# Later bias loads, a gate row written in 64-byte rows, and a last tile normalised and stored in pieces

## What was changed

There are four parts. (1) SyncE writes the bias scratch only once the four products of the burst (`BURST`, line 735) are done, and VectorE no longer waits for the bias when it writes the sink column; the identity load is issued after a few other loads. (2) The gate vector is laid out so that its scratch row is written as 128 rows of 64 bytes rather than in 4-byte elements. (3) The last tile's second half is added to the residual in two parts, its squares are summed around the mean of its first half by three ScalarE operations, the variance is put together from them by small operations, and the scaling is done in five. (4) The last tile is stored by SyncE's queue in pieces of 512, 256 and 256 KB. The other tiles' scaling is listed as three rows (`FO`, `FP`, `FP`) in place of one. The model that orders the work is given rows for the new operations, and none for the bias loads.

```diff
+LAST_DVE = [("NA",), ("EC", 0), ("NB",), ("NE",), ("EC", 1), ("ND",), ("LA",), ("LB",), ("LC",), ("LD",), ("LE",)]
+LAST_ACT = [("SA",), ("SB",), ("SC",), ("RT",)]
+LAST = {row[0] for row in LAST_DVE + LAST_ACT}
...
             e.wait_ge(s_ebv, 1)
+            e.wait_ge(s_unit, unit[BURST[-1]] + 1)
             e.dma_start(out=bass.AP(bsc_d, 0, [[QB * LB, 16], [LB, QB], [1, LB]]),
                         in_=bass.AP(Eb, 0, [[LB, 16], [0, QB], [1, LB]])).then_inc(d_bs, 16)
             e.wait_ge(d_bs, 16)
@@ -562,8 +582,7 @@
                 e.dma_start(out=A(bias, (h // 4) * KS, [[1, KW]], (h % 4) * QB, QB),
                             in_=bass.AP(bsc_d, h * QB * LB + QB - 1, [[LB - 1, QB], [1, KW]])).then_inc(d_bias, 16)
             e.wait_ge(s_gate, 1)
-            e.dma_start(out=bass.AP(gsc_d, 0, [[1, 128], [128, 16]]), in_=gateT[:, :],
-                        allow_slow_non_contiguous=True).then_inc(d_gs, 16)
+            e.dma_start(out=bass.AP(gsc_d, 0, [[16, 128], [1, 16]]), in_=gateT[:, :]).then_inc(d_gs, 16)
...
+            for n, lo, w in ((3, 0, 1024), (5, 1024, 512), (6, 1536, 512)):
+                e.wait_ge(s_lout, n)
+                e.dma_start(out=out_d.ap()[7 * 128:8 * 128, lo:lo + w], in_=tile_at(7, lo, w)).then_inc(d_last, 16)
             for i in range(4):
-                e.wait_ge(d_out[i], 32)
+                e.wait_ge(d_out[i], 16 if i == 3 else 32)
+            e.wait_ge(d_last, 48)
...
-            e.dma_start(out=identb[:, :], in_=id_d.ap()).then_inc(d_id, 16)
...
             ada_load(4)
             x_load(2)
+            e.dma_start(out=identb[:, :], in_=id_d.ap()).then_inc(d_id, 16)
...
-            for t8 in range(8):
+            for t8 in range(7):
...
+                elif kind == "RT":
+                    e.wait_ge(s_lsq, 3)
+                    e.wait_ge(s_lstat, 9)
+                    e.activation(out=l_sd[:, :], in_=l_sq[:, 2:3], func=AF.Sqrt, scale=1.0 / D, bias=l_bias[:, :]
+                                 ).then_inc(s_lrt, 1)
...
                 if j == 12:
-                    e.wait_ge(d_bias, 256)
                     e.tensor_copy(out=A(bias, KW, [[KS, 4]]), in_=cpk[:, C_SK:C_SK + 4]).then_inc(s_b32, 1)
...
+                elif kind in ("SA", "SB", "SC"):
+                    k = ("SA", "SB", "SC").index(kind)
+                    lo, w = ((0, 1024), (1024, 512), (1536, 512))[k]
+                    e.wait_ge(s_lstat, 1)
+                    e.wait_ge(s_ea, 15 + k)
+                    e.wait_ge(s_sq, 7)
+                    e.activation(out=rows(sq4, lo, w), in_=tile_at(7, lo, w), func=AF.Square, bias=l_negc[:, :],
+                                 accum_out=l_sq[:, k:k + 1]).then_inc(s_lsq, 1)
...
                                            in1=rows(lng_bc, 0, D), op0=ALU.add, op1=ALU.mult).then_inc(s_og, 1)
+                elif kind == "FP":
+                    t8, hf = row[1] // 2, row[1] % 2
+                    i2, lo = t8 % 2, hf * 1024
                     e.wait_ge(s_og, 4 * t8 + 2)
-                    for hf in range(2):
-                        lo = hf * 1024
-                        e.scalar_tensor_tensor(out=tile_at(t8, lo, 1024), in0=tile_at(t8, lo, 1024),
-                                               scalar=sd[:, i2:i2 + 1], in1=rows(lnb_bc, lo, 1024), op0=ALU.mult,
-                                               op1=ALU.add).then_inc(s_og, 1)
+                    e.scalar_tensor_tensor(out=tile_at(t8, lo, 1024), in0=tile_at(t8, lo, 1024),
+                                           scalar=sd[:, i2:i2 + 1], in1=rows(lnb_bc, lo, 1024), op0=ALU.mult,
+                                           op1=ALU.add).then_inc(s_og, 1)
+                elif kind == "NA":
+                    e.wait_ge(s_ea, 15)
+                    e.tensor_scalar(out=l_negc[:, :], in0=rsum[:, 1, 0:1], scalar1=-1.0 / 1024.0, scalar2=None,
+                                    op0=ALU.mult).then_inc(s_lstat, 1)
+                elif kind == "EC":
+                    k = row[1]
+                    lo = 1024 + k * 512
+                    e.wait_ge(s_em, 31 + k)
+                    e.scalar_tensor_tensor(out=tile_at(7, lo, 512), in0=tile_at(7, lo, 512), scalar=float(ALPHA),
+                                           in1=rows(tg_sb[1], k * 512, 512), op0=ALU.mult, op1=ALU.add,
+                                           accum_out=l_sum[:, k:k + 1]).then_inc(s_ea, 1)
+                elif kind == "NB":
+                    e.wait_ge(s_ea, 16)
+                    e.tensor_tensor(out=l_r[:, :], in0=rsum[:, 1, 0:1], in1=l_sum[:, 0:1], op=ALU.add).then_inc(s_lstat, 1)
+                    e.wait_ge(s_lstat, 2)
+                    e.scalar_tensor_tensor(out=l_h[:, :], in0=l_negc[:, :], scalar=float(D), in1=l_r[:, :], op0=ALU.mult,
+                                           op1=ALU.add).then_inc(s_lstat, 1)
+                elif kind == "NE":
+                    e.wait_ge(s_lsq, 2)
+                    e.scalar_tensor_tensor(out=l_e[:, :], in0=l_sq[:, 0:1], scalar=l_sq[:, 1:2], in1=pinv[:, :], op0=ALU.add,
+                                           op1=ALU.mult).then_inc(s_lstat, 1)
+                    e.wait_ge(s_lstat, 4)
+                    e.tensor_scalar(out=l_ep[:, :], in0=l_e[:, :], scalar1=EPS, scalar2=None, op0=ALU.add
+                                    ).then_inc(s_lstat, 1)
+                elif kind == "ND":
+                    e.wait_ge(s_ea, 17)
+                    e.wait_ge(s_lstat, 5)
+                    e.scalar_tensor_tensor(out=l_mean[:, :], in0=l_r[:, :], scalar=l_sum[:, 1:2], in1=minv[:, :], op0=ALU.add,
+                                           op1=ALU.mult).then_inc(s_lstat, 1)
+                    e.scalar_tensor_tensor(out=l_nd[:, :], in0=l_h[:, :], scalar=l_sum[:, 1:2], in1=minv[:, :], op0=ALU.add,
+                                           op1=ALU.mult).then_inc(s_lstat, 1)
+                    e.wait_ge(s_pinv, 1)
+                    e.scalar_tensor_tensor(out=l_dn[:, :], in0=l_h[:, :], scalar=l_sum[:, 1:2], in1=pinv[:, :], op0=ALU.add,
+                                           op1=ALU.mult).then_inc(s_lstat, 1)
+                    e.wait_ge(s_lstat, 8)
+                    e.scalar_tensor_tensor(out=l_bias[:, :], in0=l_nd[:, :], scalar=l_dn[:, :], in1=l_ep[:, :], op0=ALU.mult,
+                                           op1=ALU.add).then_inc(s_lstat, 1)
+                elif kind in ("LA", "LC"):
+                    lo = 0 if kind == "LA" else 1024
+                    e.wait_ge(s_lstat, 6)
+                    e.wait_ge(s_lsq, 1 if kind == "LA" else 3)
+                    e.scalar_tensor_tensor(out=tile_at(7, lo, 1024), in0=tile_at(7, lo, 1024), scalar=l_mean[:, :],
+                                           in1=rows(lng_bc, lo, 1024), op0=ALU.add, op1=ALU.mult).then_inc(s_lout, 1)
+                elif kind in ("LB", "LD", "LE"):
+                    lo, w = dict(LB=(0, 1024), LD=(1024, 512), LE=(1536, 512))[kind]
+                    if kind == "LB":
+                        e.wait_ge(s_lrt, 1)
+                        e.reciprocal(out=l_sd[:, :], in_=l_sd[:, :]).then_inc(s_lout, 1)
+                    e.wait_ge(s_lout, 2 if kind == "LB" else 4)
+                    e.scalar_tensor_tensor(out=tile_at(7, lo, w), in0=tile_at(7, lo, w), scalar=l_sd[:, :],
+                                           in1=rows(lnb_bc, lo, w), op0=ALU.mult, op1=ALU.add).then_inc(s_lout, 1)
...
-            cols = np.r_[2 * D + (j - 16) * 256:2 * D + (j - 15) * 256]
+            cols = np.concatenate([2 * D + np.arange(128) * 16 + 2 * (j - 16) + h for h in range(2)])
-    cp[:, C_BG:C_BG + 16] = np.asarray(b_ada, f)[0, 2 * D:].reshape(16, 128).T
+    cp[:, C_BG:C_BG + 16] = np.asarray(b_ada, f)[0, 2 * D:].reshape(128, 16)
```

More of the change, by code:

```diff
@@ L70 @@
 ACT_US = dict(unit=0.5, V=0.4, Gs=0.2, c0=1.14, BP=0.75, E1=1.5, H=0.72, E2=1.3, EV=0.91, LT=1.03, MU=0.55, SD=1.2,
-              Z=0.75, SQ=2.4)
+              Z=0.75, SQ=2.4, SA=1.3, SB=0.9, SC=0.9, RT=0.25)
 DVE_US = dict(glu=0.6, gsa=0.18, gsb=0.17, MX=0.74, NM=0.14, DN=0.15, RD=0.1, Y=0.34, VA=0.6, VB=0.6,
-              TS=0.6, TM=0.6, W=0.75, mred=0.1, tap=1.2, half=0.65, EM=0.67, EA=1.25, NMN=0.25, FO=5.4)
+              TS=0.6, TM=0.6, W=0.75, mred=0.1, tap=1.2, half=0.65, EM=0.67, EA=1.25, NMN=0.25, FO=2.5, FP=1.25,
+              EC=0.65, NA=0.2, NB=0.4, NE=0.4, ND=0.8, LA=1.2, LB=1.4, LC=1.2, LD=0.65, LE=0.65)
 TABLE_US, HOP, STEP, MB_US, X_US = 1.28, 0.35, 0.18, 3.1, 1.6
-TABLE = dict(Gs="exp", Gb="exp", E1="exp", A="silu", C="silu", Z="silu", SD="ln", SQ="sqrt")
+TABLE = dict(Gs="exp", Gb="exp", E1="exp", A="silu", C="silu", Z="silu", SD="ln", SQ="sqrt", SA="sqrt", SB="sqrt", SC="sqrt", RT="sqrt")
 def stage_order():
@@ L208, in needs @@
         if k == "xt":
-            return [("pe", units[-1])] if n == 0 else [("PW", 7 if n in (1, 4) else 15)] + ([("FO", n - 4)] if n > 4 else [])
```

(29 more changed lines are left out.)

## The program it belongs to

```python
def banded_sink_attention(q, k, v, rel_bias, sinks):
    # blocks of 128 queries, each over 256 keys; 16 query heads, 4 key/value heads
    ...
    bias = rel_bias.astype(f32)[t5_bucket(jnp.maximum(dist, 0))]
    ...
    scores = jnp.where(valid[None, :, None, None], scores + bias, jnp.finfo(f32).min)
    ...
def reference(x, c, w_ada, b_ada, w_in, rel_bias, sinks, conv_w, conv_b, conv_ln_g,
              conv_ln_b, w_pw, b_pw, w_out, ln_g, ln_b):
    c_act = jax.nn.silu(c)
    for l in range(DEPTH):
        mod = (c_act @ w_ada[l] + b_ada[l])[:, None, :]
        shift, scale, gate = jnp.split(mod, 3, axis=-1)
        h = x * (1.0 + scale) + shift
        proj = h @ w_in[l]
        q, k, v, g_attn, glu_a, glu_b, g_conv = jnp.split(proj, SPLIT_POINTS, axis=-1)
        y_attn = banded_sink_attention(q, k, v, rel_bias, sinks[l]) * jax.nn.silu(g_attn)
        y_conv = conformer_conv(glu_a, glu_b, conv_w[l], conv_b[l], conv_ln_g[l], conv_ln_b[l],
                                w_pw[l], b_pw[l]) * jax.nn.silu(g_conv)
        y = jnp.concatenate([y_attn, y_conv], axis=-1) @ w_out[l]
        x = layer_norm(ALPHA * x + gate * y, ln_g[l], ln_b[l])
    return x
```

## Where the time went without the edit

| what | before |
|---|---|
| median of 3 runs | 684.93 us (684.87 to 686.43) |
| profiled execution, its own time | 685.32 us |
| its span, slowest core (core 2) | 683.8 us |
| all cores | 679.7 to 683.8 us |
| busy in the span: TensorE / VectorE / ScalarE | 533.2 / 486.6 / 307.5 us |
| DMA share and rate, 120 to 142 us | 1.01, 188 GB/s |
| DMA share, 185 to 190 us, and 190 to 195 us | 1.01, then 0.28 |
| TensorE busy, 175 to 200 us | 24.9 of 25 us |
| SyncE issuing the 16 bias loads, from 39.05 us | 8.80 us |
| GpSimd issuing two 512 KB loads of `wout` | 173.59 us |
| GpSimd issuing the identity load, ahead of the first chunk | 0.69 us |
| last output matmul ends (modelled) | 664.4 us |

### Its profile

One profiled execution on the slowest core, in us unless ns is written; L12 is line 12 of the kernel. 1 busy time (PEld: TensorE's weight loads), 2 busy tenths in 40 slices (PEclk: granted clock), 3 DMA queues, 4 the chain that ended last, 5 costly groups with the idle time before them and its releaser, 6 DMA issues.

```text
span 683.8 us, 11342 instructions; the slowest of 8 cores (679.7 to 683.8 us)
## 1 busy us (share of the span) xinstructions
PE 533.2 (78%) x3691; PEld 268.0 (39%) x3746; DVE 486.6 (71%) x741; ACT 307.5 (45%) x683; POOL 53.9 (8%) x95
## 2 busy tenths in 40 slices
PE   0111115289999999999999999999986999999980
PEld 0111112145444448554455545444432444444430
DVE  1000000069999978999999999999998888567773
ACT  1111101136312158636997988999577045012111
POOL 2211112101000100000000000000210000000000
PEclk9999999579999999999999999999997999999995
DMA  8999999999953874338369645377999940355422
GB/s 141 191 189 191 191 187 188 190 244 173 169 96 63 129 119 64 61 62 125 62 103 158 101 82 90 59 121 97 74 169 227 203 130 12 134 163 184 124 88 96
DMA packets 21784, 89.76 MB, mean 131 GB/s; under 512 B 4288, under 2 KB 5472, under 8 KB 14944
## 3 DMA queue, kind: packets, MB, share of 16 engines
q0 software_dynamic: 13712, 76.58, 62.6%
q1 hardware_dynamic: 8016, 12.46, 6.9%
HBM read 139.00 MB, written 8.79 MB: 216 GB/s over the span
## 4 chain that ended last, share of the span: by engine, by line
PE 56%; DMA 20%; issue 8%; ACT 8%; DVE 5%; POOL 0%; DVEq 0%; ACTq 0%; POOLq 0%
PE psf L691 33%; PE psf L872 15%; DMA wb<-wada 14%; DMA wres<-wslabs 3%; DVE vT L1104 2%; DMA wb<-wslabs 2%; PE psf L735 2%; ACT P L959 2%; PE psf L841 1%; PE psf L801 1%; ACT Pb L969 1%; PE psf L789 1%; ACT L959 1%; PE psf L702 1%; ACT PT L976 1%
## 5 line engine op out<-in xcount | busy, mean ns | idle before, releaser
L1104 DVE SCALAR_TENSOR_TENSOR vT<-uT,cpk,vT 128x512 f32<-128x512 f32 (+1 forms) x390 | 316.1, 871 | 4.2 <-ACT vT L935 1.0
L691 PE MATMUL psf<-hT,wb 128*128 128x512 bf16 (+1 forms) x1310 | 259.2, 351 | 4.6 <-DMA wb<-wslabs 1.6
L691 PEld LDWEIGHTS psf<-hT,wb 128*128 128x128 bf16 x1344 | 115.2, 98 | 132.2 <-issue 6.2
L691 PE MATMUL psf<-chl,wb 128*128 128x2 bf16 x768 | 23.4, 164 | 101.3 <-DMA wb<-wada 101.3
L1052 DVE COPY mtmp<-psf 128x2 f32<-128x2 f32 x16 | 2.5, 159 | 121.7 <-PE psf L691 121.7
L889 ACT ACTIVATE hT<-xst,modT,s1T 128x640 bf16<-128x640 f32 (+1 forms) x32 | 26.5, 864 | 113.1 <-DVE s1T L1057 80.9
L691 PEld LDWEIGHTS psf<-chl,wb 128*128 128x128 bf16 x768 | 22.3, 101 | 106.2 <-issue 104.8
L872 PE MATMUL psf<-woutb,yTa 128*128 128x512 bf16 x249 | 59.9, 379 | 1.5 <-DVE sgcT L1165 1.2
L872 PE MATMUL psf<-woutb,sgcT 128*128 128x512 bf16 x251 | 59.7, 379 | 0.3
L959 ACT ACTIVATE P<-psf,nm 128x161 f32<-128x161 f32 x128 | 48.7, 396 | 4.5 <-DVE nm L1112 4.2
L1021 ACT ACTIVATE sq<-vT,nmean 128x2048 bf16<-128x2048 f32 x7 | 14.0, 2000 | 79.2 <-DVE nmean L1200 79.2
(11 more groups left out here) (103 smaller groups left out, 525.5 us busy)
## 6 DMA issues: line engine op xcount, KB each, us to landing
wb<-wada POOLq DMA_DIRECT2D x24, 1024.0 KB, 20.0
wb<-wslabs POOLq DMA_DIRECT2D x19, 1024.0 KB, 10.9
woutb<-wout POOLq DMA_DIRECT2D x16, 512.0 KB, 18.9
vT<-xs SPq DMA_DIRECT2D x7, 1024.0 KB, 7.7
out<-vT POOLq DMA_DIRECT2D x7, 1024.0 KB, 4.6
xst<-xT POOLq DMA_DIRECT2D x8, 640.0 KB, 24.3
xst<-xT POOLq DMA_DIRECT2D x8, 512.0 KB, 29.0
wres<-wslabs POOLq DMA_DIRECT2D x2, 1024.0 KB, 26.4
```

Of the source, the lines that this page charges most:

```text
L691: ins = e.matmul(out, lhsT=l, rhs=r, start=(i == 0), stop=(i == len(pairs) - 1))
L1104: e.scalar_tensor_tensor(out=acc[:, lo:lo + n], in0=ub[:, 2 + j + lo:2 + j + lo + n], scalar=cpk[:, C_CW + r * 31 + j:C_CW + r * 31 + j + ...
```

## Measured

The edit cost 0.95% of the run time.

| what | before | after |
|---|---|---|
| median, timed together (4 runs each) | 685.20 us | 691.97 us (691.2 to 693.45) |
| ratio | | 1.0095, 95% interval 1.0076 to 1.0115 |
| profiled execution, its own time | 685.32 us | 691.20 us |
| span, slowest core | 683.8 us (core 2) | 689.3 us (core 5) |
| spans of all cores | 679.7 to 683.8 us | 683.2 to 689.3 us |

The change makes the kernel about 1% slower. The last two lines of the table hold the account: the last output matmul ends 12.1 us later, and what follows it is 6.6 us shorter; 12.1 - 6.6 = 5.5 us, the difference of the spans.

What follows compares the result with a forecast made beforehand. It took DMA to bound the kernel to 142 us, then TensorE, then after 664.4 us a chain of VectorE, ScalarE and one store. 684.9 - 3.5 - 5 + 11 = 687.4, rounded to 687.5 us; range 678 to 692 us.

Steps and rivals of the forecast that it cites:

- its direction: Whole kernel: slower than before, chance 0.50, against 0.26 for within 0.3% and 0.24 for faster.
- its main term: After the opening: 11 us lost because ScalarE's first bias copy waits for late loads, ahead of four Q evacuations.
- The middle: Stretch from 142 us to the last output matmul at 664.4 us: 11 us lost through the late bias.
- a scratch write landing at about 193 us: After the burst: the bias scratch write starts at about 173 us into a full DMA queue and takes until then.
- The way named to the other side: Middle: write lands by 185 us, loads by 195, TensorE hardly waits, about 678 us in all; faster was given 0.24.
- The other step: Middle: TensorE fills four banks to 194.3 us, then waits about 12 us for an evacuation, with loads landed about 204 us.
- VectorE would shift too and little be caught up: Middle: VectorE's gated products follow TensorE's and shift too, so little of the loss is regained later; no separate size.
- The opening: DMA-bound stretch to 142 us: 3.5 us gained as the bias traffic leaves it and the identity issue stops delaying it.
- The end: After the last output matmul at 664.4 us: 5 us gained, from earlier scaling and a smaller last transfer.
- Arithmetic: End: squares, root and most scaling no longer follow one another over whole tiles; scaling ends some 2.8 us earlier.
- The store: End: the last transfer is 256 KB instead of 1 MB, worth 2 us.
- The gate row: Writing the gate's scratch row in 64-byte rows: off the path, with no gain or loss counted.

## Review

### Why the prediction was right in its direction and its main term

**The main cause.** The kernel is slower because the bias, loaded only after the burst, is not there when ScalarE's list comes to its first copy. ScalarE then waited 26.1 us, four finished Q products stayed in their banks, and TensorE waited 14.35 us for an eviction. With the late loads kept and only that copy moved behind the evictions of the first Q slab and most of those of slab A1, two slabs later, the kernel took 679.46 us against 695.72 us of the kernel before beside it, with no such wait. With only the late loads put into the kernel before, it took 708.88 us, 13.2 us more, and the wait was there on all eight cores (12.9 to 15.6 us). These three were timed on one chip; the changed kernel as it stands was timed on two others, slower than the kernel before by 6.8 and by 4.6 us.

**The middle, forecast as 11 us lost: right in kind, mis-sized.** Measured, it is 13.1 us more from the end of the burst to the first output matmul, on the slowest cores and by the medians of the eight. The wait was forecast as about 12 us, from a scratch write landing at about 193 us, 16 loads landing at about 204 us and four banks full at 194.3 us. Two steps of this do not follow from their own numbers. From 173 us a write of 28.1 us lands at 201 us; 193 follows only if the rest of the write runs off fast once the queue of loads is empty at 191 us, which the forecast does not say. The trace shows just that: from 177.5 to 191 us the write's packets took turns with the loads' (424 and 428 packets), and the 102 that were left then went in 2.6 us, so that the first bias load was issued at 193.69 us. The way named to the other side, a write landing by 185 us, did not come about. The other step is the wait: from 194.3 to 204 us it is 9.7 us and not 12. The wait was 14.35 us on the slowest core and 12.2 to 14.6 us over all, for three reasons: the bias was there at 206.0 us, as the issue of the 16 loads took 9.94 us instead of 8.8 and the last load 2.79 us; TensorE stopped at 193.2 us; and the copy and the first eviction took 1.6 us more. No term held what came behind the wait: the clock fell to half in it, and the 22 matmuls that followed took 7.74 us, 352 ns each, where 90 took 20.02 us, 222 ns each, at full clock: 22 x 0.13 = 2.9 us. That VectorE would shift too and little be caught up was right: it was idle from 205 to 215 us.

**The opening, forecast as 3.5 us gained: right where it was measured, not passed on by every core.** The wait for the last opening slab ended 1.8 to 5.4 us earlier, core by core, median 3.5. At the end of the burst 0.3 to 5.2 us were left, median 3.0; the slowest core after the change kept 0.3 us of 2.7, as its next 128 matmuls took 19.40 us, where 17.5 us were seen on the slowest core before. The clock came back to 1.00 at about 145 us in both kernels, so matmuls that start earlier run at 0.50 for longer. The metric is the slowest core, so the median is not what counts.

**The end, forecast as 5 us gained: 6.6 us, and the shares were wrong.** Arithmetic was put at 2.8 us and gave 1.4, since VectorE had 1.28 us of tile 6 to finish behind the last output matmul, where the kernel before had none. The store was put at 2 us, for the smaller last transfer, and gave 5.2: 2.6 us of transfer and 2.6 us of the time behind the last byte, which no term of the sum held. Smaller pieces and SyncE's queue came together, so which of them gave the 5.2 us is not shown.

**The gate row, forecast off the path: right in the profile that was read, and not on every chip.** In that profile the slowest core had no wait for `wout`; two others had 0.2 and 1.6 us, which shows how near it was. With the 64-byte row put alone into the kernel before, it took 1.6 us less (685.5 against 687.1 us). On the chip where the kernel before took 695.72 us, the last tile's parts with the 4-byte gate row took 690.78 us and the whole change with early bias 682.66 us; the first waits 2.5 to 6.7 us for `wout` on every core, the second on none. The last two of these loads took a median of 34.3 us to land with the first and 28.9 us with the second.

**The sum.** Forecast 687.5 us, measured 691.97. That is 0.03 us inside the end of the stated range (678 to 692 us), which is luck. The terms were -3.5, -5 and +11 (net +2.5 us); by the slowest core before and after they came out as about -1, -6.6 and +13, 5.5 us of span. The last matmul moved by 12.1 us: -1.0 of opening, +14.35 of wait, +2.9 of half clock, less about 3 of small waits that vanished and 1.3 that the first wide products ran faster (32 matmuls in 8.61 us, before in 9.88), which leaves 0.1 us open. The main misses are the size of the wait with the clock behind it, and the opening's gain, of which little reached the slowest core; the end, larger than forecast, hid a part of both.

### What to carry to other kernels

A load may be made later only as far as the place of its first user in that engine's list: not when the data is needed by the computation, but when the engine comes to the instruction that waits for it. Here the traffic was moved out of a crowded stretch, and the place of its user was left to a model that does not know of the load. In place of the 3 us that this frees in the opening, the kernel before lost 13.2 us with the late loads alone; with the one copy moved too, the 3 us stayed. And a write of many small elements is not free just because nobody waits for it: look at what its neighbours in the DMA engines are in time for, on all cores and not only the slowest.

### What the runs showed of the hardware that was not expected

- The time behind the last byte depends on how the last store was made. With GpSimd's queue storing last it was about 4.1 us in the kernel before, 3.9 us with only the bias late and 3.8 us with only the gate row changed. With SyncE's queue storing last it was about 1.5 us in the changed kernel, 1.5 us with only the last tile changed and 1.3 us in the changed kernel with the copy moved. SyncE's last wait for another engine is 3.1 us in the kernel before and 0.5 us in the changed one. The last store alone was not moved in any run, so the size of the pieces and the queue are not told apart here.
- A write of small packets beside a queue of large ones gets about as many packets as they do, not as many bytes: 377 against 381 in 12.5 us, and 501 against 517 in 20 us. So a write of 384 KB in 768-byte packets took 28.1 us beside a full queue, and 21.05 us where the queue ran empty before its end.
- A wait of 14 us on TensorE brought its granted clock from 1.00 to 0.50, and the matmuls behind it took 2.9 us more.
- The same kernel took 685.2, 695.7 and 687.1 us in three comparisons. The 4-byte gate write is probably a part of the 10 us more of the second: beside it, two other kernels with that write waited 1.6 to 9.0 us for `wout`, and those without it never. No profile of the kernel before was taken there, and the rest is open.
